# Which queue loads the cached memory of a two-layer decoder step: keys and expert blocks by SyncE, values by GpSimd

## The chip, the core and the metric

The kernel runs on one core of one Trainium2 chip. The time is the device time of one execution in microseconds (us), lower is better; 1725.54 us is the median of three runs before the change. Five engines work side by side and meet at semaphores: TensorE (PE, with its weight loads as PEld), VectorE (DVE), ScalarE (ACT), GpSimd (POOL) and SyncE (SP). SyncE computes nothing here, it only issues transfers between HBM and SBUF. Transfers are moved by the core's 16 DMA engines, and each is issued by one of the engines on a queue of its own: q1 is SyncE's in the profile, q0 GpSimd's, q10 ScalarE's.

## The reference, cut to what matters

One inference step of a two-layer decoder, in float32, for 256 prompt tokens and 8 samples of 4 new tokens each. Per layer: a mixer (gated linear recurrence), a cross-attention of 4 heads into 256 memory tokens, and a mixture of experts, with a layer norm behind each.

```python
def memory_attention(x, mem_k, mem_v, w_mq, w_mo):
    q = (x @ w_mq).reshape(bsz, T, MEM_HEADS, MEM_HD)
    s = jnp.einsum('bthd,bmhd->bhtm', q, mem_k).astype(jnp.float32) * (MEM_HD ** -0.5)
    p = jax.nn.softmax(s, axis=-1).astype(mem_v.dtype)
    o = jnp.einsum('bhtm,bmhd->bthd', p, mem_v).reshape(bsz, T, MEM_HEADS * MEM_HD)
    return o @ w_mo
```

The prompt's memory keys and values are computed from its memory tokens. Each of the 8 samples has cached keys and values of its own, 256 x 1024 floats each (1024 KB), and they are read from HBM: 8 loads of keys and 8 of values per layer. The mixture of experts has 32 experts (4 groups of 8) with gate, up and down matrices; all their weights are read once per layer.

## The kernel before, in words

The program is written engine by engine, with every wait written out. Four things about it matter here.

**Loads by SyncE.** `sync` (L373) issues nearly all loads, in one fixed order, and waits before each until its place in SBUF is free. Dense weights come in units of 2048 KB (128 rows of 16 KB) into the four slots of `W`. Behind the mixer of a layer follow the 16 loads of the cached memory (L443 to L455): 8 of keys, then 8 of values, each 128 rows of 8 KB, into six places, `KV[0]` to `KV[5]` (`HOMES` is 6), used in turn. Then follow the expert blocks (L458 on).

**Waits of the memory loads.** Keys 0 to 5 start when the mixer's last head is done. Ahead of key 6 the remaining dense units of the layer are issued. Keys 6 and 7 and values 0 to 5 each wait until the scores of one more sample are computed (`ssc`, one count per sample), since that frees a place; values 6 and 7 wait for the products of the first and second value (`pv_done`). A landing is counted per place (`kv_in0` to `kv_in5`), and `kv_loads` (L346) says how many loads a place has had when load i of layer l is there.

**The expert ring.** The weights of a layer come in 96 blocks of 2048 KB: 8 gangs of 4 experts, 12 blocks each. They go through a ring of 8 places: 0, 1, 6 and 7 are slots of `W` (those of the query weights mq0, mq1 and of the output weights mo0, mo1), 2 and 3 are `EXTRA` in scratch, which overlaps the attention's buffers, 4 and 5 are `MEMB`, which holds the prompt's memory. So blocks 0 and 1 wait for the use of mq0 and mq1, blocks 2 to 5 for the end of the attention (`oa_ready`) and two stores, blocks 6 and 7 for the last projection. Every later block waits until TensorE has used the block eight before it (`unit_done`). TensorE starts on them when the attention's projection, the norm, the routing and the gathering of the first gang's tokens are done.

**TensorE in the attention** (`attention`, L807): queries (L639), scores of the first half of the prompt (L824), scores of samples 0 to 5 (L816), scores of the second half, a turn of the probabilities (L833), scores of samples 6 and 7, prompt products (L841), the values of samples 0 to 3 (`sample_values`, L845, matmuls L852), prompt products again, the values of samples 4 to 7, and then the output projection (`project_out`, L694 and L710), with the samples' result turned in between (L881).

GpSimd (`gpsimd`, L483) issues small loads and the outputs. In the attention it clears `QM` (L585), stores the prompt's values mem_v (L587) when the mixer's filling work is done, and then waits for that store and for the attention's end before it clears accumulators (L592 to L594).

Of the kernel before, what the change touches and what calls it, by code (L numbers as in the profile page):

```python
# [57 lines left out]
def build(nc, I, O):  # L58

    _, SEQ, D = I["x_prompt"].shape  # L60
    DB, DS, _ = I["x_sample"].shape
# [26 lines left out]
    HOMES = 6  # L88
# [11 lines left out]
    with ctx:  # L100
        sems = {}

        def S(name):
            if name not in sems:
                sems[name] = ctx.enter_context(nc.semaphore(name))
            return sems[name]
# [99 lines left out]
        KV = [r.take(2 * D) for _ in range(HOMES)]  # L206
# [59 lines left out]
        def ring_order(l, n):  # L266

            return [r for r in range(RING) if l and ring_units[r] and UNIT[l - 1, ring_units[r]] % SLOTS == n % SLOTS][0] if l else n
# [45 lines left out]
        def number(stage, name=None):  # L314

            return max(n for n, j in jobs[stage] if name is None or j[1] == name) + 1
# [28 lines left out]

        def kv_loads(l, i):  # L346

            uses = [n % HOMES for n in range(2 * DB)]
            return l * uses.count(i % HOMES) + uses[:i + 1].count(i % HOMES)


        per_layer = dict(
# [7 lines left out]
        def count_at(name, l, n):  # L360

            return l * per_layer[name] + n
# [10 lines left out]
        @block.sync  # L373
        def _(sp):
            for t in range(PT_):
                sp.dma_start(X[:, t, :], I["x_prompt"][0, t * P:(t + 1) * P, :]).then_inc(S("x_in"), 16)
            sp.dma_start(X[0:NS, PT_, :], I["x_sample"].rearrange("b t d -> (b t) d")).then_inc(S("x_in"), 16)

            def used(n):

                l, name = units[n][:2]
                if name.startswith("out") or name.startswith("mo"):
                    i = 2 * l + (name[:2] == "mo")
                    sp.wait_ge(S("mix_unit"), 2 * i + int(name[-1]) + 1)
                else:
                    stage = [s for s in (("in", l), ("fill", l), ("mq", l)) if name in [j[1][1] for j in jobs[s]]][0]
                    sp.wait_ge(S("pipe_full"), number(stage, name))

            n = 0
            rm1 = None  # L390
            for l in range(DEPTH):
                end = max(UNIT[k] for k in UNIT if k[0] == l) + 1
                start = min(UNIT[k] for k in UNIT if k[0] == l)
                s_in = (I["state_hgrn"], I["state_gla"])[l][0].rearrange("b h k v -> h k b v")
                s_out = O[("hgrn_s", "gla_s")[l]][0].rearrange("b h k v -> h k b v")
                p_out = O[("hgrn_p", "gla_p")[l]][0, 0]
                def load_dense(n):

                    sp.dma_start(W[:, n % SLOTS, :], I["dense"][DENSE.index(units[n])]).then_inc(S(f"w_in{n % SLOTS}"), 16)

                def ring_done(r):

                    sp.wait_ge(S(f"unit_done{l - 1}"), rm1 * (GANGS * UNITS) + (GANGS * UNITS - RING + r + 1))

                for n in sorted(range(start, start + SLOTS), key=lambda n: ring_order(l, n)):
                    if l:
                        ring_done(ring_order(l, n))
                    load_dense(n)
                    if n == start:
                        if l:  # L410
                            ring_done(5)
                        sp.dma_start(VP, mem_src).then_inc(S("mem_in"), 16)
                if l:

                    sp.wait_ge(S("ln_done"), 9 * l)
                sp.dma_start(MIX[l]["s0"], s_in[0]).then_inc(S(f"s0_in{l}"), 16)
                early, late, s0 = slice(0, DB // 2), slice(DB // 2, DB), MIX[l]["s0"]
                n = start + SLOTS
                for h in range(HEADS):
                    while done_in_head(l, n - SLOTS) <= h:  # L420
                        used(n - SLOTS)
                        load_dense(n)
                        n += 1

                    sp.wait_ge(S("state_half"), count_at("state_half", l, h + 1))
                    sp.dma_start(s_out[h][:, early], s0[:, early]).then_inc(S("early_out"), 16)
                    sp.wait_ge(S("state_new"), count_at("state_new", l, h + 1))
                    sp.dma_start(s_out[h][:, late], s0[:, late]).then_inc(S("state_out"), 16)
                    sp.dma_start(p_out[h], MIX[l]["sf"]).then_inc(S("state_out"), 16)
                    sp.wait_ge(S("early_out"), count_at("early_out", l, 16 * (h + 1)))  # L430
                    if h + 1 < HEADS:
                        sp.dma_start(s0[:, early], s_in[h + 1][:, early]).then_inc(S(f"s0_in{l}"), 16)
                    sp.wait_ge(S("state_out"), count_at("state_out", l, 32 * (h + 1)))
                    if h + 1 < HEADS:
                        sp.dma_start(s0[:, late], s_in[h + 1][:, late]).then_inc(S(f"s0_in{l}"), 16)

                def load_unit(n, gang):

                    rows = expert_rows[n % UNITS]
                    sp.dma_start(ring_slot(l, n % RING).unsqueeze(1), rows[:, bass.ds(gang + l * GANGS, 1), :]).then_inc(S(f"ring{n % RING}_in{l}"), 16)  # L440


                for i in range(2 * DB):  # L443
                    if i == 0:
                        sp.wait_ge(S("rms"), count_at("rms", l, HEADS))
                    elif i == HOMES:
                        while n < end:
                            used(n - SLOTS)
                            load_dense(n)
                            n += 1  # L450
                    if HOMES <= i < HOMES + DB:
                        sp.wait_ge(S("ssc"), count_at("ssc", l, i - HOMES + 1))
                    elif i >= HOMES + DB:
                        sp.wait_ge(S("pv_done"), count_at("pv_done", l, i - HOMES - DB + 1))
                    sp.dma_start(KV[i % HOMES], I["memory"][l, i]).then_inc(S(f"kv_in{i % HOMES}"), 16)  # L455


                for r in range(RING):  # L458
                    if ring_units[r]:
                        used(UNIT[l, ring_units[r]])  # L460
                    elif not ring_units[:r].count(None):

                        sp.wait_ge(S("memk_out"), 16 * (l + 1))
                        sp.wait_ge(S("memv_out"), 16 * (l + 1))
                        sp.wait_ge(S("oa_ready"), count_at("oa_ready", l, TT))
                    load_unit(r, 0)
                sp.wait_ge(S("rounds_known"), count_at("rounds_known", l, 1))
                rm1 = sp.value_load(rounds[0:1, 0:1], min_val=0, max_val=ROUNDS - 1)


                with sp.Fori(0, rm1 * (GANGS // 2) + (GANGS // 2 - 1)) as ii:
                    for n in range(2 * UNITS):
                        sp.wait_ge(S(f"unit_done{l}"), ii * (2 * UNITS) + (n + 1))
                        load_unit(n + RING, (ii * 2 + (n + RING) // UNITS) % GANGS)
                for n in range(2 * UNITS - RING):
                    sp.wait_ge(S(f"unit_done{l}"), rm1 * (GANGS * UNITS) + ((GANGS - 2) * UNITS + n + 1))
                    load_unit(n + RING, GANGS - 2 + (n + RING) // UNITS)
# [5 lines left out]
        def _(pool):  # L483
# [52 lines left out]
            for l in range(DEPTH):  # L536
# [48 lines left out]
                pool.memset(QM, 0.0).then_inc(S("qm_zero"), 1)  # L585
                pool.wait_ge(S("pipe_free"), number(("fill", l)))
                pool.dma_start(O["mem_v"][l, 0].rearrange("(i p) h d -> p i (h d)", p=P), VP).then_inc(S("memv_out"), 16)  # L587


                pool.wait_ge(S("memv_out"), 16 * (l + 1))  # L590
# [18 lines left out]
        def _(pe):  # L609
# [197 lines left out]
            def attention(l):  # L807
# [37 lines left out]
                def sample_values(b):  # L845

                    n = DB + b
                    pe.wait_ge(S(f"kv_in{n % HOMES}"), 16 * kv_loads(l, n))
                    values = KV[n % HOMES].rearrange("p (i d) -> p i d", i=MT_)
                    for i in range(MT_):  # L850
                        for h in range(MH):
                            last = mm(ps[h * NS:(h + 1) * NS, 4, 0:MHD], QM[:, b, i * MH + h, :], values[:, i, h * MHD:(h + 1) * MHD],  # L852
                                      start=(b == 0 and i == 0), stop=(b == DB - 1 and i == MT_ - 1))
                    last.then_inc(S("pv_done"), 1)
# [16 lines left out]
                for b in range(DB // 2):  # L871
                    sample_values(b)
# [780 lines left out]
```

## Time and profile before

| | |
|---|---|
| median of three runs | 1725.54 us (1725.3 to 1726.26) |
| the profiled execution: its own time, its span | 1727.07 us, 1725.4 us |
| mean granted TensorE clock | 0.927 |
| busy: PE, DVE, ACT, POOL | 84%, 22%, 14%, 6% of the span |
| moved by DMA | 535.12 MB, mean 310 GB/s |
| bytes on q1 (SyncE), q10 (ScalarE), q0 (GpSimd) | 522.08, 6.29, 5.88 MB |
| SyncE's waits for the scores of a sample (L455 <- L816) | 91.3 us in 16 waits |

The profile is of one execution. Its span runs from the first to the last instruction; the execution's own time holds a little more. An instruction that issues a transfer is short; the time to landing is a figure of its own. A group's idle time is what stood before its instructions, with the engine or transfer that ended it. The chain that ended last is followed back from the end: a piece called DMA is time in which the work waited for a landing. The granted clock is the share of TensorE's full 2.4 GHz.

### The profile page before, as it was taken

The page shows a single profiled execution, that of the slowest core. Times are in us where ns is not written, and L with a number is a line of the kernel's source. Part 1 is how long each engine was busy: PE and PEld are TensorE (multiplying, and loading weights), DVE is VectorE, ACT ScalarE, POOL GpSimd, SP SyncE. Part 2 cuts the span into 40 slices and gives each one's busy share as a digit, 9 for nine tenths or more (in the row PEclk, how much of TensorE's full clock was granted, in tenths as well). Part 3 has the DMA queues.
Part 4 walks back from the last instruction along what each step waited for, and adds up shares of the span by engine and source line. Part 5 has one row for each costly group of instructions (what it writes and reads, how often), then busy time and mean ns, then how long its engine had stood idle before and what let it go on. Part 6 is the DMA issues. An engine that isn't in the chain of part 4 may idle for free.

```text
span 1725.4 us, 21191 instructions
## 1 busy us (share of the span) xinstructions
PE 1441.7 (84%) x8882; PEld 735.0 (43%) x8882; DVE 378.4 (22%) x898; ACT 240.2 (14%) x470; POOL 111.7 (6%) x260
## 2 busy tenths in 40 slices
PE   8999999999777686677799999999997667776873
PEld 6675547553322132223476555475543213221320
DVE  1045430151100110111410343401511011101105
ACT  2222201111100000000122221012101000000100
POOL 5222000000000000000002130000000000000000
PEclk9999999999988889888899999999999888988887
DMA  8333545959999999999623253548789999999993
GB/s 311 147 125 124 175 162 225 397 232 404 426 428 428 428 428 428 429 427 428 270 98 127 96 175 137 190 195 356 303 332 428 427 428 428 428 429 427 428 428 125
DMA packets 59629, 535.12 MB, mean 310 GB/s; under 512 B 5454, under 2 KB 22894, under 8 KB 26672
## 3 DMA queue, kind: packets, MB, share of 16 engines
q1 hardware_dynamic: 55904, 522.08, 73.3%
q0 software_dynamic: 1936, 5.88, 1.1%
q10 hardware_dynamic: 1728, 6.29, 1.1%
q8 instruction: 45, 0.74, 0.2%
q14 instruction: 16, 0.13, 0.0%
HBM read 521.75 MB, written 12.49 MB: 310 GB/s over the span
## 4 chain that ended last, share of the span: by engine, by line
PE 48%; DMA 46%; DVE 3%; ACT 2%; issue 1%; SPq 0%; POOL 0%; ACTq 0%; DVEq 0%
DMA W<-in_experts 44%; PE ps L639 13%; PE ps L694 6%; PE ps L673 6%; PE ps L956 5%; PE ps L654 2%; PE ps L936 2%; PE ps L794 1%; PE ps L615 1%; DMA scr<-in_memory 1%; PE ps L727 1%; PE ps L632 1%; PE ps L824 1%; PE ps L710 1%; PE ps L816 1%
## 5 line engine op out<-in xcount | busy, mean ns | idle before, releaser
L956 PE MATMUL ps<-W,scr 128*32 128x512 f32 x1536 | 226.9, 728 | 101.6 <-DMA W<-in_experts 99.6
L639 PE MATMUL ps<-XT,W 128*128 128x288 f32 x896 | 227.2, 416 | 3.4 <-ACT XT L1051 2.1
L639 PEld LDWEIGHTS ps<-XT,W 128*128 128x128 f32 x896 | 173.6, 195 | 53.7 <-ACT XT L1051 2.9
L1558 DVE TENSOR_TENSOR scr<-scr,ps 128x512 f32<-128x512 f32 x16 | 11.0, 689 | 711.5 <-PE ps L956 711.5
L936 PE MATMUL ps<-scr,X 128*128 128x128 f32 (+1 forms) x864 | 160.7, 316 | 0.3 <-DVE scr L1510 0.3
L956 PEld LDWEIGHTS ps<-W,scr 128*32 128x32 f32 x1536 | 48.6, 123 | 253.9 <-DMA W<-in_experts 156.0
L956 PE MATMUL ps<-scr 128*32 128x512 f32 x768 | 108.3, 692 | 57.9 <-DMA scr<-in_experts 57.9
L936 PEld LDWEIGHTS ps<-scr,X 128*128 128x128 f32 (+1 forms) x864 | 124.4, 196 | 55.2 <-issue 21.0
L956 PE MATMUL ps<-MEMB,scr 128*32 128x512 f32 x768 | 101.3, 667 | 28.3 <-DMA MEMB<-in_experts 28.3
L673 PE MATMUL ps<-W,MEMB 128*128 128x512 f32 x256 | 113.4, 596 | 1.3 <-ACT MEMB L1078 0.8
L919 PE MATMUL ps<-scr 128*128 128x512 f32 x144 | 79.7, 667 | 3.1 <-ACT scr L1229 2.3
L956 PEld LDWEIGHTS ps<-scr 128*32 128x32 f32 x768 | 24.0, 119 | 134.7 <-DMA scr<-in_experts 88.6
L673 PEld LDWEIGHTS ps<-W,MEMB 128*128 128x128 f32 x256 | 47.6, 190 | 57.5 <-issue 54.8
L956 PEld LDWEIGHTS ps<-MEMB,scr 128*32 128x32 f32 x768 | 24.3, 117 | 90.9 <-issue 69.5
L1538 DVE TENSOR_TENSOR scr<-scr,ps 128x512 f32<-128x512 f32 x72 | 49.4, 687 | 52.1 <-PE ps L919 51.8
L1221 ACT ACT_TABLE_LOAD x16 | 20.5, 1283 | 272.3 <-PE ps L956 272.3
L694 PE MATMUL ps<-W,XT 128*128 128x512 f32 x128 | 57.0, 601 | 0.0
L694 PE MATMUL ps<-W,scr 128*128 128x512 f32 x128 | 55.9, 595 | 0.7 <-DVE scr L1385 0.7
L1213 ACT ACTIVATE scr<-ps 128x512 f32<-128x512 f32 x18 | 10.8, 597 | 287.9 <-PE ps L956 275.0
L919 PEld LDWEIGHTS ps<-scr 128*128 128x128 f32 x144 | 26.0, 212 | 53.8 <-issue 32.9
L654 PE MATMUL ps<-W,XT 128*128 128x512 f32 x96 | 42.0, 593 | 1.2 <-ACT scr L1076 1.2
L1229 ACT ACTIVATE scr<-ps 128x1024 f32<-128x1024 f32 x16 | 16.4, 1024 | 169.8 <-PE ps L956 169.8
(286 smaller groups left out, 1238.3 us busy)
## 6 DMA issues: line engine op xcount, KB each, us to landing
W<-in_experts SPq DMA_DIRECT2D x96, 2048.0 KB, 35.5
scr<-in_experts SPq DMA_DIRECT2D x48, 2048.0 KB, 35.9
MEMB<-in_experts SPq DMA_DIRECT2D x48, 2048.0 KB, 32.9
W<-in_dense SPq DMA_DIRECT2D x33, 2048.0 KB, 8.9
scr<-in_memory SPq DMA_DIRECT2D x32, 1024.0 KB, 10.7
out_gla_s<-scr SPq DMA_DIRECT2D x8, 512.0 KB, 3.0
GB<-in_ln_g ACTq DMA_DIRECT2D x6, 512.0 KB, 4.7
GB<-in_ln_b ACTq DMA_DIRECT2D x6, 512.0 KB, 5.8
```

The costliest lines, as they stand in the source:

```text
L615: mm(ps[:, bank, :], ones[:], X[:, 0, 0:HALF] if what is None else what, start=True, stop=True)
L632: last = tr(bank[:, k * P:k * P + ROWS[t]], X[0:ROWS[t], t, (4 * h + k) * P:(4 * h + k + 1) * P], ident[0:ROWS[t], 0:ROWS[t]])
L639: last = mm(bank[:, 0:NT], w[:, k, c * P:(c + 1) * P], XT[:, k, :], start=(k == 0), stop=(k == KC - 1))
L654: last = mm(bank[:, :], XT[:, k, cols(c)], w[:, k, :], start=(k == 0), stop=(k == KC - 1))
L673: last = mm(bank, memT[:, k, c * P:(c + 1) * P], w[:, k, :], start=(k == 0), stop=(k == KC - 1))
L694: last = mm(ps[:, 2 * t + j, :], src[:, k, cols(t)], w[j][:, k, :], start=(k == 0), stop=(k == KC - 1))
L710: last = mm(ps[q * NS:(q + 1) * NS, 4, 0:D // 4], src[:, k, SEQ:NT], w[q // 2][:, k, q % 2 * (D // 4):(q % 2 + 1) * (D // 4)], start=(k == ...
L919: last = mm(ps[:, 7 - n % 2, :], PWT[:, cols(t)], Y[:, j * HALF:(j + 1) * HALF], start=True, stop=True)
L936: last = mm(ps[:, k // 4, (k % 4) * P:(k % 4 + 1) * P], pairs_of_x(t)[:, k // 2, :, k % 2], PG[0:ROWS[t], t, :, :].rearrange("p j c -> p ( ...
L956: last = mm(ps[j * CAP:(j + 1) * CAP, bank, :], x[:, k, j * CAP:(j + 1) * CAP], w[:, j, i, c * HALF:(c + 1) * HALF], start=(part % 4 == 0 ...
L1221: fn(SG, ps[:, 2, :], ACT.Silu).then_inc(S(f"sg{l}"), 1)
L1538: ins = tt(a, a, ps[:, bank, :], ALU.add)
```

## The change

The keys (loads 0 to 7) and the expert blocks stay on SyncE. The values (loads 8 to 15) are issued by GpSimd, behind its store of mem_v, with the same waits as before and on semaphores of their own, `values_in0` to `values_in5`. `kv_loads` counts keys and values apart. SyncE's expert loop now follows directly on key 7.

```diff
         def kv_loads(l, i):
 
-            uses = [n % HOMES for n in range(2 * DB)]
-            return l * uses.count(i % HOMES) + uses[:i + 1].count(i % HOMES)
+            first = i // DB * DB
+            uses = [n % HOMES for n in range(first, first + DB)]
+            return l * uses.count(i % HOMES) + uses[:i - first + 1].count(i % HOMES)
...
-                for i in range(2 * DB):
+                for i in range(DB):
                     if i == 0:
                         sp.wait_ge(S("rms"), count_at("rms", l, HEADS))
                     elif i == HOMES:
@@ -448,10 +449,8 @@
                             used(n - SLOTS)
                             load_dense(n)
                             n += 1
-                    if HOMES <= i < HOMES + DB:
+                    if HOMES <= i:
                         sp.wait_ge(S("ssc"), count_at("ssc", l, i - HOMES + 1))
-                    elif i >= HOMES + DB:
-                        sp.wait_ge(S("pv_done"), count_at("pv_done", l, i - HOMES - DB + 1))
                     sp.dma_start(KV[i % HOMES], I["memory"][l, i]).then_inc(S(f"kv_in{i % HOMES}"), 16)
...
                 pool.dma_start(O["mem_v"][l, 0].rearrange("(i p) h d -> p i (h d)", p=P), VP).then_inc(S("memv_out"), 16)
+                for i in range(DB, 2 * DB):
+                    if i < HOMES + DB:
+                        pool.wait_ge(S("ssc"), count_at("ssc", l, i - HOMES + 1))
+                    else:
+                        pool.wait_ge(S("pv_done"), count_at("pv_done", l, i - HOMES - DB + 1))
+                    pool.dma_start(KV[i % HOMES], I["memory"][l, i]).then_inc(S(f"values_in{i % HOMES}"), 16)
...
                     n = DB + b
-                    pe.wait_ge(S(f"kv_in{n % HOMES}"), 16 * kv_loads(l, n))
+                    pe.wait_ge(S(f"values_in{n % HOMES}"), 16 * kv_loads(l, n))
```

## Rows read from the trace of the kernel before

**Rows 1.** The page's part 4, the chain that ended last, by line.
```profile
DMA W<-in_experts 44%; PE ps L639 13%; PE ps L694 6%; PE ps L673 6%; PE ps L956 5%; PE ps L654 2%; PE ps L936 2%; PE ps L794 1%; PE ps L615 1%; DMA scr<-in_memory 1%; PE ps L727 1%; PE ps L632 1%; PE ps L824 1%; PE ps L710 1%; PE ps L816 1%
```
**Rows 2.** Stretches: engines' busy us, then granted clock, DMA share, GB/s.
```profile
274.00:280.00 6.00, 6.00 (x26) 4.69 (x26) 0.23 (x1) 0.41 (x1) 0.00 (x0) 1.00 1.06 449
298.40:326.00 27.60, 24.86 (x306) 18.22 (x298) 5.88 (x12) 9.21 (x24) 0.00 (x0) 1.00 1.01 414
371.50:388.70 17.20, 15.39 (x87) 9.73 (x89) 7.60 (x35) 1.01 (x3) 0.00 (x0) 1.00 0.01 1
388.70:824.00 435.30, 327.97 (x2072) 121.73 (x2064) 52.35 (x95) 35.05 (x47) 0.00 (x0) 0.89 1.00 426
```
**Rows 3.** The chain in order of time: start us, us, what ended the piece.
```profile
315.48 10.29 DMA scr<-in_memory
...
326.89 7.06 PE ps L694 x16
...
386.59 7.07 PE ps L956 x64
...
1193.91 1.93 PE ps L852 x16
1195.84 7.74 PE ps L694 x16
```
**Rows 4.** SyncE's timeline, layer 0: start us, us, what it issued.
```profile
297.20 18.60 SPq L455 DMA_DIRECT2D scr<-in_memory  x10
315.85 0.90 SPq L440 DMA_DIRECT2D W<-in_experts  x2
```
**Rows 5.** Shorter stretches, columns as in rows 2.
```profile
258.50:281.00 22.50, 21.50 (x93) 16.67 (x92) 0.23 (x1) 3.74 (x8) 0.72 (x1) 1.00 0.93 373
...
297.20:298.40 1.20, 1.20 (x28) 0.76 (x24) 0.44 (x2) 0.66 (x3) 0.00 (x0) 1.00 0.24 27
...
313.50:326.00 12.50, 10.53 (x148) 7.12 (x152) 0.00 (x0) 1.86 (x4) 0.00 (x0) 1.00 1.02 423
```
**Rows 6.** TensorE's timeline in the attention of layer 0, idle time in brackets.
```profile
296.07 5.39 PE L816 MATMUL ps<-scr 128*32 128x256 f32 x96
...
305.92 1.93 PE L816 MATMUL ps<-scr 128*32 128x256 f32 x32
...
313.49 3.66 PE L852 MATMUL ps<-scr 128*32 128x256 f32 x64 [0.78 <-DVE scr L1456]
317.08 3.84 PE L841 MATMUL ps<-scr,MEMB 128*128 128x128 f32 x32
...
323.33 1.07 PE L852 MATMUL ps<-scr 128*32 128x256 f32 x16 [0.55 <-DMA scr<-in_memory]
325.82 1.07 PE L852 MATMUL ps<-scr 128*32 128x256 f32 x16 [1.41 <-DMA scr<-in_memory]
```
**Rows 7.** The page's part 6, transfers issued: KB each, median us to landing.
```profile
W<-in_experts SPq DMA_DIRECT2D x96, 2048.0 KB, 35.5
```
**Rows 8.** DMA from 250 to 300 us: queue q0, and the issues with us to landing.
```profile
q0 software_dynamic: 272, 1.05, 5.1%
...
W<-in_dense SPq DMA_DIRECT2D x3, 2048.0 KB, 17.2
...
out_mem_v<-MEMB POOLq DMA_DIRECT2D x1, 1024.0 KB, 19.7
...
GB<-in_ln_b ACTq DMA_DIRECT2D x1, 512.0 KB, 20.0
```
**Rows 9.** GpSimd's timeline and waits around the attention of layer 0.
```profile
259.51 0.72 POOL L587 DMA_DIRECT2D out_mem_v<-MEMB  x1 [8.39 <-ACT MEMB L1082]
...
POOL scr L592 <- ACT XT L1200: 74.7, 1, 74.7
```
**Rows 10.** GpSimd's two stores of mem_k (L577), 1024 KB each: landing.
```profile
DMA to landing us min/median/max: 4.8/5.4/6.1
```
**Rows 11.** A stretch of layer 1's attention, columns as in rows 2.
```profile
1194.00:1196.00 2.00, 2.00 (x17) 0.73 (x18) 0.00 (x0) 0.03 (x1) 0.00 (x0) 0.50 0.96 410
```

## The prediction

> **What bounds the kernel now.** I read the chain that ended last, by line, first: almost half of it is the landing of expert blocks, 1% that of the cached memory (`in_memory`), nearly all the rest TensorE [rows 1]. So two stages matter to this change: the expert loop, which it may start better supplied, and the cross-attention in front of it, where the values are loaded.
>
> The expert loop is bound by transfers. In layer 0 from 388.7 to 824.0 us the DMA engines are fully busy at 426 GB/s [rows 2]: 185.4 MB, which is 88 blocks of 2048 KB (184.5 MB), so 88 of the layer's 96. The other 8 fill the ring beforehand, and from 371.5 to 388.7 the engines stand still at 1 GB/s [rows 2]: **the ring is full 17 us before the first block is given back**. TensorE takes its first block at 386.59 [rows 3], and a slot comes free only when it has been used. The end of the loop therefore follows the start of TensorE's first unit, not the landing of blocks 0 and 1.
>
> The cross-attention, in its second half, is bound by transfers too. SyncE issues keys 6 and 7 and all eight values from 297.2 us, and blocks 0 and 1 at 315.85, behind the last value [rows 4]. From 313.5 to 326 the engines are fully busy at 423 GB/s [rows 5]. TensorE waits for value 6 until 323.33 and value 7 until 325.82 (0.55 and 1.41 us idle), then goes on at once with the output projection, L694 [rows 6]. In the chain this is the 10.29 us piece ended by the last value, with L694 at 326.89 [rows 3]; layer 1 has the same pattern. A microsecond added to the last value's landing is a microsecond added to all that follows.
>
> **The change, part by part.** *Keys stay on SyncE.* Same issues, same waits.
>
> *Blocks 0 and 1 move forward.* They no longer stand behind the values' waits on `ssc` and `pv_done`. What SyncE still waits for (the key waits on `ssc` 1 and 2, the use of mq0 and mq1) is over early: mq0 and mq1 are used up before any score is computed, and the scores of six samples start at 296.07 and take 5.39 us together, 0.9 each [rows 6]. So key 7 goes out at 298.1 and blocks 0 and 1 at about 298.6 and 299.0 (0.43 us each [rows 4]) instead of 315.85 and 316.3: 17 us earlier.
> What this gains is nothing: the ring was full 17 us early already. The blocks 2 to 7 wait for the attention's end and the last projection as before, so they move with TensorE and keep those 17 us.
> What it costs: two blocks are 4096 KB = 4.194 MB [rows 7]; at 423 GB/s [rows 5], **9.9 us of a stretch that has no idle transfer time**. They come in front of or between the values, and the last value lands later by whatever of them is moved before it.
>
> *Values move to GpSimd's queue.* They are then on queue q0 beside the blocks on q1, and the question is how two queues share. The trace has one such meeting: the store of mem_v on q0 (1 MB) at 259.5, beside three dense units on q1 (6 MB) and two norm loads on q10 (1 MB together). The store took 19.7 us, the later norm load 20.0 [rows 8]. If every queue moves one row in turn (16 KB on q1, 4 KB on q0 and q10), 1 MB of 4 KB rows is through after 256 rows of each, 6.3 MB; at 373 GB/s [rows 5] that is 16.9 us. The measured 19.7 is near it, so a row at a time is what I take. That a row is the unit is also in the packets: q0 has 272 for 1.05 MB [rows 8], the 256 rows of 4 KB and 16 small ones.
>
> With 8 KB value rows beside 16 KB block rows, values get a third while the blocks last. Data flows from 298.4 on, 1.2 us after the first issue [rows 4, 5]. A load of 1024 KB (1.049 MB, one unit) takes 2.48 us at 423 GB/s. From some 300.7 (the first value's issue at 299, GpSimd's 0.7 us and about 1 us until data flows) q1 holds about 1.1 units of keys and 4 of blocks. The keys share equally: 2.2 units, 5.4 us, so key 7 lands near 308 instead of by 306.9, when its products now start without a wait [rows 6]; that 1.2 us delays the softmax and is hidden behind the later waits. The blocks then take 6 units at two thirds, to 321. By then 3.1 of 8 values are in; the other 4.9 need 12.2 us, to about 333. The direct sum says the same: 10 units from 298.4 end at 323.2 and the last value lands 2.6 us behind that, 14 units end at 333.1, and 2.6 us behind it is **335.7 against 325.8: +9.9 us**. So it is for every share in which the blocks end first (0.61 for the values: 8 units against 5.1), the engines never being idle. The backlog holds: value 7 is issued after the second value's products, near 316, with 5 MB still queued.
>
> *GpSimd's own side.* Eight issues per layer of about 0.72 us, as the store's, on an engine that waits idle for 74.7 us there [rows 9]; behind them stand only the waits for mem_v and the attention's end, and the clearing of ACC, later than all values. This idle time hides them; without it they would cost 8 x 0.72 = 5.8 us per layer. The two 1 MB stores of mem_k on this queue land in 4.8 and 6.1 us [rows 10], so a landing on it can differ by 0 to 1.3 us per layer, and I take 0, since the last value is behind a backlog. The separate semaphores cost nothing.
>
> *TensorE's clock.* In layer 1, behind the same two waits for values, the granted clock was 0.50 (the 1.2 GHz level) from 1194 to 1196 [rows 11]; value 7's products took 1.93 us instead of 1.07, the projection's first 16 matmuls 7.74 instead of 7.06 [rows 3, 6]. That is 1.5 us, paid now in layer 1 alone. The added idle time lies mainly before value 2 and value 3 (316 to 325), with 3.8 us of prompt products behind it. So layer 0 may pay too (+1.5) or layer 1 no more (-1.5); I take 0.
>
> *Sum.* 2 layers x 9.9 = 19.8 us, on the profiled execution's own 1727.07: 1746.9. That execution is 1.5 above the median of 1725.54, so the median goes to **1745.4**. No change and any change within 0.2% (3.5 us) can't be told apart here.
>
> **The rivals.**
> 1. *The forecast's neighbours:* two queues together move more (449 GB/s over 274 to 280 with a store among them [rows 2]): the 14.68 MB take 32.7 us instead of 34.7, +7.9 per layer, 1741. Or the clock and landing terms both go the wrong way, 2 x 2.8 more, 1751.
> 2. *Values served first:* q0 gets all eight value rows that an engine moves of one load in a turn (128 rows over 16 engines, 64 KB) against one block row of 16 KB, a share of 0.8, or it gets everything. Then blocks wait, but so does key 7 on q1: four values first are 9.9 us, so it lands near 315 (with a share of 0.8 near 316) and its products end at 316 to 317 instead of 307.9. Everything up to the values' products then starts 8.4 to 9.3 us later, 322 to 323 instead of 313.49; from there the work alone is 3.66 for four values, 3.84 prompt products and 3.7 for four values [rows 6], to 333 or 334, or 335 where value 7, issued in the middle of it, lands last, against 326.9 now: +6 to +8 per layer, 1738 to 1741. Against it: the store, whose 16 rows per engine in one turn would have been through in some 5 us of shared time, not 19.7. The Trainium skill (DMA: Bandwidth & Descriptors, Queues, rings and completion order) says that an engine goes round its queues a packet at a time and calls 9 to 17 descriptors typical of one, which would make this rival the likelier; the trace, with q0's packets of one row, does not bear it out.
> 3. *GpSimd's descriptors come late.* If VectorE's work held up every issue, at most its 5.88 us of busy time in the stretch [rows 2] would be added per layer: 1757. For it: nothing in these rows; against: the backlog. The Trainium skill (SBUF — State Buffer, section SBUF: two separate sides) states that such transfers starve while VectorE runs certain copies; no run here shows it.
> 4. *Not slower, even faster:* the bandwidth ceiling belongs to the one queue, and two queues lift it. All 14.68 MB would have to pass in the 24.8 us that the present 10.49 MB need, 592 GB/s; beyond that point the two waits, 1.96 us per layer, shrink as well: 1721.6 to 1725.5. Against it: 449 is the best row.
> 5. *The blocks don't really move*, something still holding SyncE: 1725.5. The issues in rows 4 show nothing that would.
>
> **How the numbers follow.** Forecast with its neighbours (1741 to 1751) 0.78, rival 2 0.09, rival 3 0.06, rival 4 0.04 (mostly faster), rival 5 0.03. The range runs from rival 2's lower end, 1738, to just above the forecast's upper end, 1752; left out are rivals 4 and 5 and most of rival 3, about 0.12. Faster 0.03, same 0.04, slower 0.93.
>
> **What would show it.** Right: SyncE's first two block issues near 299, not 316; eight loads on q0 per layer, landing in some 7 us for the first and over 15 for the middle ones; L852 waiting about 10 us more per layer for values; L694 beginning near 336.7; 423 GB/s kept until 334; the first unit near 396.5 and the loop after it as long as before. Wrong: L694 near 327 with the blocks landing later than 334 (values served first at no cost to the keys), a rate well above 430 in the stretch, or an expert loop that ends earlier relative to its first unit, which would mean the two blocks were needed sooner than I read.

## The result and the profile after

The changed kernel is slower: 1749.22 us median of 4 runs (1746.68 to 1752.35) against 1725.42, ratio 1.0145, 95% interval 1.0125 to 1.0166. Timed again, beside the experiments, it was 1743.33 (4 runs) against 1726.47 (19 runs), ratio 1.0101, interval 1.0087 to 1.0116. The forecast of 1745.4 lies between the two medians. The profiled execution took 1746.70 us, with a span of 1745.0 (before: 1727.07 and 1725.4), so the two traces differ by 19.6 us; where those are is shown first. Line numbers of the changed kernel are 5 higher in TensorE's program: L852 is now L857, L694 is L699.

SyncE's timeline in layer 0, where [rows 4] had ten loads and then the blocks at 315.85:

```profile
294.86 1.19 SPq L454 DMA_DIRECT2D scr<-in_memory  x2
296.09 1.04 SPq L441 DMA_DIRECT2D W<-in_experts  x2
342.39 0.80 SPq L441 DMA_DIRECT2D scr<-in_experts  x2
```

Blocks 0 and 1 do go out right behind key 7. The values are on GpSimd's timeline, here the first two and the last two, with what each waited for in brackets:

```profile
296.85 0.56 POOL L592 DMA_DIRECT2D scr<-in_memory  x1 [38.97 <-PE ps L821]
297.72 0.53 POOL L592 DMA_DIRECT2D scr<-in_memory  x1 [0.31 <-PE ps L821]
...
312.55 0.53 POOL L592 DMA_DIRECT2D scr<-in_memory  x1 [6.18 <-PE ps L857]
318.72 0.53 POOL L592 DMA_DIRECT2D scr<-in_memory  x1 [5.64 <-PE ps L857]
```

TensorE's timeline from the values' products to the output projection, to be held against [rows 6]:

```profile
311.15 1.07 PE L857 MATMUL ps<-scr 128*32 128x256 f32 x16 [0.78 <-DVE scr L1461]
316.46 1.93 PE L857 MATMUL ps<-scr 128*32 128x256 f32 x16 [4.24 <-DMA scr<-in_memory]
320.79 1.93 PE L857 MATMUL ps<-scr 128*32 128x256 f32 x16 [2.40 <-DMA scr<-in_memory]
323.31 1.84 PE L857 MATMUL ps<-scr 128*32 128x256 f32 x16 [0.59 <-DMA scr<-in_memory]
325.08 3.84 PE L846 MATMUL ps<-scr,MEMB 128*128 128x128 f32 x32
328.85 3.01 PE L857 MATMUL ps<-scr 128*32 128x256 f32 x48
333.27 1.07 PE L857 MATMUL ps<-scr 128*32 128x256 f32 x16 [1.41 <-DMA scr<-in_memory]
334.27 7.13 PE L699 MATMUL ps<-W,XT 128*128 128x512 f32 x16
```

Before, the first four values needed no wait at all, and the last two (6 and 7) were waited for; now values 1, 2 and 3 are each waited for, and of the last two only value 7. The idle times, 8.64 us against 1.96, do not add up to the loss, since the products between these waits are slower (1.93 us instead of 1.07), and the granted clock says why. Stretches, columns as in [rows 2]:

```profile
298.00:330.00 32.00, 24.00 (x242) 16.37 (x234) 5.71 (x12) 7.36 (x18) 3.42 (x7) 0.84 1.01 422
...
316.00:318.00 2.00, 1.54 (x16) 0.59 (x16) 0.00 (x0) 0.00 (x0) 0.00 (x0) 0.50 1.00 418
...
328.00:330.00 2.00, 2.00 (x33) 1.45 (x35) 0.00 (x0) 0.95 (x2) 0.00 (x0) 1.00 1.02 422
...
380.00:397.00 17.00, 15.19 (x93) 9.57 (x95) 6.74 (x30) 1.01 (x3) 0.00 (x0) 1.00 0.00 1
397.00:833.00 436.00, 327.84 (x2076) 121.54 (x2072) 52.33 (x95) 35.04 (x47) 0.00 (x0) 0.89 1.01 427
```

From 298 to 330 the DMA engines are full, at 422 GB/s: no more than the 423 of [rows 5], for 4.19 MB more. From 316 on the clock is at 0.50, the 1.2 GHz level, after TensorE had stood idle; that costs nothing in this trace, because by 328 it is back at 1.00 and the landing of value 7 at 333.2 decides. From 380 to 397 the engines are idle again, 17 us, and the expert loop behind it is what it was: 427 GB/s.

The chain in order of time, layer 0 and then layer 1:

```profile
297.72 18.69 DMA scr<-in_memory
...
318.72 14.50 DMA scr<-in_memory
...
394.05 7.07 PE ps L961 x64
...
1198.51 15.13 DMA scr<-in_memory
1213.68 1.07 PE ps L857 x16
1214.75 7.06 PE ps L699 x16
```

One piece of 10.29 us for a value's landing [rows 3] has become two, 18.69 and 14.50. The measure that I use from here on is the time from the start of the samples' scores to the start of the output projection, read from TensorE's timeline in each trace; beside it stands the time from there to the first expert unit.

| kernel (all in us) | layer 0 | layer 1 | projection to first unit, layers 0 and 1 |
|---|---|---|---|
| before | 30.75 | 31.63 | 59.77, 60.81 |
| changed | 40.54 | 40.45 | 59.78, 60.25 |
| changed, second trace | 40.44 | 40.63 | 59.78, 60.13 |
| hold_eight | 30.64 | 30.54 | 59.78, 60.13 |
| blocks_on_sp | 40.55 | 40.39 | 59.78, 60.13 |
| one_block | 35.69 | 35.76 | 59.77, 60.13 |
| hold_two | 41.34 | 41.35 | 61.30, 61.91 |
| half_rows | 40.68 | 40.82 | 59.79, 60.13 |
| block_early | 30.74 | 30.69 | 59.77, 60.14 |
| eight_places | 28.36 | 28.36 | 59.78, 60.12 |

In the changed kernel these stretches are 9.79 and 8.82 us longer. The rest of the 19.6 us is the sum of small differences of both signs elsewhere: the scores of layer 0 start 2.34 us earlier, the way from layer 0's first unit to layer 1's scores is 2.6 longer, and nothing else is over 1.3.

### The profile page after: what moved, and what is told of

Its sections match the earlier page's. It is cut to its first block, busy times and chain, and to the rows that moved or that the text cites. A ratio compares the mean times of both kernels' runs of the same rounds, so it can differ in the third digit from the quotient of the medians.

```text
span 1745.0 us, 21191 instructions
## 1 busy us (share of the span) xinstructions
PE 1450.5 (83%) x8882; PEld 739.3 (42%) x8882; DVE 378.1 (22%) x898; ACT 240.0 (14%) x470; POOL 119.7 (7%) x276
## 4 chain that ended last, share of the span: by engine, by line
DMA 48%; PE 46%; DVE 2%; ACT 2%; issue 1%; SPq 0%; POOL 0%; ACTq 0%; DVEq 0%
DMA W<-in_experts 44%; PE ps L644 13%; PE ps L678 6%; PE ps L699 6%; PE ps L961 5%; DMA scr<-in_memory 4%; PE ps L659 2%; PE ps L941 2%; PE ps L620 2%; PE ps L799 1%; PE ps L732 1%; PE ps L637 1%; PE ps L715 1%; PE ps L900 0%; ACT XT L1056 0%
## 5 line engine op out<-in xcount | busy, mean ns | idle before, releaser
L961 PE MATMUL ps<-W,scr 128*32 128x512 f32 x1536 | 218.7, 705 | 94.6 <-DMA W<-in_experts 92.7
L941 PE MATMUL ps<-scr,X 128*128 128x128 f32 (+1 forms) x864 | 166.0, 324 | 0.0
L941 PEld LDWEIGHTS ps<-scr,X 128*128 128x128 f32 (+1 forms) x864 | 128.3, 202 | 55.3 <-issue 23.1
L961 PE MATMUL ps<-MEMB,scr 128*32 128x512 f32 x768 | 107.3, 701 | 28.2 <-DMA MEMB<-in_experts 28.2
L699 PE MATMUL ps<-W,scr 128*128 128x512 f32 x128 | 55.9, 595 | 0.7 <-DVE scr L1390 0.7
L699 PE MATMUL ps<-W,XT 128*128 128x512 f32 x128 | 56.3, 595 | 0.0
## 6 DMA issues: line engine op xcount, KB each, us to landing
scr<-in_memory POOLq DMA_DIRECT2D x16, 1024.0 KB, 19.7
```

Of the source, the lines that this page charges most:

```text
L699: last = mm(ps[:, 2 * t + j, :], src[:, k, cols(t)], w[j][:, k, :], start=(k == 0), stop=(k == KC - 1))
L941: last = mm(ps[:, k // 4, (k % 4) * P:(k % 4 + 1) * P], pairs_of_x(t)[:, k // 2, :, k % 2], PG[0:ROWS[t], t, :, :].rearrange("p j c -> p ( ...
L961: last = mm(ps[j * CAP:(j + 1) * CAP, bank, :], x[:, k, j * CAP:(j + 1) * CAP], w[:, j, i, c * HALF:(c + 1) * HALF], start=(part % 4 == 0 ...
```

## The experiments

Theory A is the prediction's: the loss is 4.19 MB per layer moved ahead of the last value, in a stretch that has no idle transfer time, and the earlier start of blocks 0 and 1 is worth nothing. Theory B puts the loss down to GpSimd's queue itself. Theory C says that any traffic on q1 starves q0.

**The changed kernel again.** 

> The changed kernel once more, timed beside the runs below. Theory A (blocks 0 and 1, 4.19 MB per layer, are moved ahead of the last value in a stretch without idle transfer time): 1745 to 1752 us, as the four runs of it so far. It also shows whether the two groups of times seen there (1746.7 and 1752) come back.

1743.33 us (1742.0 to 1746.04), a little under the 1745 to 1752 expected. The attention's stretches repeat within 0.2 us, but not by the same path. TensorE's timeline in layer 0:

```profile
325.51 5.50 PE L846 MATMUL ps<-scr,MEMB 128*128 128x128 f32 x32
330.94 3.74 PE L857 MATMUL ps<-scr 128*32 128x256 f32 x64
```

Here the low clock lasted into the prompt products (5.50 us instead of 3.84), and values 4 to 7 then ran on without the last wait: the dip used that wait up, and the stretch is still 40.44 us. The two groups of times did not come back; runs of one kernel differ by several us (one_block, below, by 13.7). The ten traces show where part of this lies: from layer 0's first expert unit to layer 1's scores, the same work in all, they take between 775.3 (this one) and 784.3 us (hold_two); the changed kernel's first trace took 780.2. Why is left open.

**hold_eight: values on GpSimd, blocks behind the last value.**

```diff
+                sp.wait_ge(S("pv_done"), count_at("pv_done", l, DB))
                 for r in range(RING):
                     if ring_units[r]:
                         used(UNIT[l, ring_units[r]])
```

> The values stay on GpSimd's queue, but SyncE waits for the last value's products before it issues block 0. Theory A (the cost is the blocks' bytes ahead of the last value): back to the kernel before, 1724 to 1727 us, TensorE waiting about 2 us per layer for values again. Theory B (the cost is GpSimd's queue itself: slower issue or landing): the loss stays, 1740 us or more. If both have a part, the time lies between and says how much is the queue's.

1727.12 us, ratio 1.0009, interval 1.0000 to 1.0018: back at the kernel before. TensorE's timeline has the two old waits:

```profile
311.38 3.66 PE L858 MATMUL ps<-scr 128*32 128x256 f32 x64 [0.78 <-DVE scr L1462]
...
321.14 1.07 PE L858 MATMUL ps<-scr 128*32 128x256 f32 x16 [0.46 <-DMA scr<-in_memory]
323.61 1.07 PE L858 MATMUL ps<-scr 128*32 128x256 f32 x16 [1.40 <-DMA scr<-in_memory]
```

0.46 and 1.40 us, where [rows 6] had 0.55 and 1.41. So eight 1 MB loads per layer, issued by GpSimd instead of SyncE, cost at most 0.2%; theory B falls.

**blocks_on_sp: the kernel before, with blocks 0 and 1 ahead of the values on the one queue.**

```diff
                     sp.dma_start(KV[i % HOMES], I["memory"][l, i]).then_inc(S(f"kv_in{i % HOMES}"), 16)
+                    if i == DB - 1:
+                        for r in range(2):
+                            used(UNIT[l, ring_units[r]])
+                            load_unit(r, 0)
...
-                for r in range(RING):
+                for r in range(2, RING):
```

> The kernel before, all loads on SyncE's one queue, but blocks 0 and 1 issued directly behind key 7 and ahead of the values. Theory A: the same loss without GpSimd's queue, 2 x 9.9 us, about 1745 us; the first value's products start near 318 instead of 313.5 in layer 0, the last value lands 9.9 us later. Theory B (GpSimd's queue): no loss, 1725 us.

1749.23 us, ratio 1.0128 (1.0112 to 1.0144): the whole loss, with GpSimd's queue out of it. TensorE's timeline shows how one queue serves the same bytes:

```profile
316.02 1.94 PE L856 MATMUL ps<-scr 128*32 128x256 f32 x16 [5.56 <-DMA scr<-in_memory]
318.42 1.94 PE L856 MATMUL ps<-scr 128*32 128x256 f32 x16 [0.46 <-DMA scr<-in_memory]
...
333.37 1.07 PE L856 MATMUL ps<-scr 128*32 128x256 f32 x16 [1.40 <-DMA scr<-in_memory]
334.37 7.13 PE L698 MATMUL ps<-W,XT 128*128 128x512 f32 x16
```

The first value comes at 316.02, behind both blocks, the later ones follow 2.5 us apart, and the last at 333.37, 0.1 us from the changed kernel's 333.27. The order differs, the sum does not.

**one_block: the changed kernel, with block 1 behind the last value.**

```diff
                 for r in range(RING):
+                    if r == 1:
+                        sp.wait_ge(S("pv_done"), count_at("pv_done", l, DB))
                     if ring_units[r]:
```

> The changed kernel with block 0 alone moved forward; block 1 waits for the last value's products. Theory A (bytes ahead of the last value): half the loss, 2.10 MB at 423 GB/s = 5.0 us per layer, about 1735 us. Theory C (any block on q1 beside the values starves q0, whatever its size): most of the loss stays, above 1740 us.

1736.66 us, ratio 1.0075 (1.0045 to 1.0105); the stretch is 35.69 us, 4.94 longer than before for 2.10 MB (the forecast was 5.0). In layer 1 it is 35.76, 5.1 above block_early's 30.69. The four runs reach from 1731.4 to 1745.1, so it is the stretches that decide: the cost is in proportion to the bytes, and theory C falls.

**half_rows: the changed kernel, with rows of 8 KB for blocks 0 and 1.**

```diff
-                    load_unit(r, 0)
+                    if r < 2:
+                        for half in (slice(0, 2 * D), slice(2 * D, 4 * D)):
+                            sp.dma_start(ring_slot(l, r)[:, half], expert_rows[r][:, l * GANGS, half]).then_inc(S(f"ring{r}_in{l}"), 16)
+                    else:
+                        load_unit(r, 0)
```

TensorE's wait for these two places counts 16 more.

> The changed kernel with blocks 0 and 1 each loaded by two transfers with rows of 8 KB instead of one with rows of 16 KB. Theory A with rows in turn: values and blocks now share equally, so the second value is there some 4 us earlier (its products near 312 instead of 316.5 in layer 0) and blocks 0 and 1 land some 4 us later, but the last value lands at the same time: about 1746 us, unchanged. If the queues share by bytes or by transfers: no wait moves.

1745.77 us (2 runs), ratio 1.0116 (1.0098 to 1.0134). TensorE's timeline:

```profile
312.59 1.07 PE L861 MATMUL ps<-scr 128*32 128x256 f32 x16 [0.33 <-DMA scr<-in_memory]
317.58 1.59 PE L861 MATMUL ps<-scr 128*32 128x256 f32 x16 [3.91 <-DMA scr<-in_memory]
322.57 1.94 PE L861 MATMUL ps<-scr 128*32 128x256 f32 x16 [3.40 <-DMA scr<-in_memory]
...
333.45 1.07 PE L861 MATMUL ps<-scr 128*32 128x256 f32 x16 [0.66 <-DMA scr<-in_memory]
```

The second value is there 3.9 us earlier than in the changed kernel (312.59 against 316.46), the last at the same time (333.45 against 333.27), and the slowest of the blocks' transfers took 26.6 us to land instead of 22.6. The size of a row sets how two queues share, as rows in turn would have it: beside rows of 8 KB the values' products start 5.0 us apart, twice the 2.5 us that a value took alone on one queue (blocks_on_sp). The Trainium skill (DMA: Bandwidth & Descriptors, Queues, rings and completion order) has the engines go round by packets, and calls 9 to 17 descriptors typical of one. The trace agrees with going round by packets if a packet is one row: in the changed kernel, from 297 to 340 us, q0's 8.39 MB are counted as 1152 packets, 1024 rows of 8 KB and 16 small ones per load. How many descriptors a row makes, no run here shows.

**hold_two: the changed kernel, with the blocks held to their old moment.**

```diff
+                sp.wait_ge(S("pv_done"), count_at("pv_done", l, 2))
                 for r in range(RING):
```

> The changed kernel with blocks 0 and 1 held until the second value's products, which is where they were issued before the change, but there behind the values on the same queue. Theory A with rows in turn (16 KB of a block against 8 KB of a value): at that point about 2.4 values are still to be moved, and at a third of the rate they need nearly as long as with the blocks ahead: 1741 to 1746 us. If the queues were served by age, or q0 first: 1725 to 1728 us.

1757.18 us, ratio 1.0180 (1.0164 to 1.0195): worse than the change, and worse than expected. SyncE's timeline, and then TensorE's:

```profile
312.66 0.81 SPq L441 DMA_DIRECT2D W<-in_experts  x2
```

```profile
320.36 1.07 PE L858 MATMUL ps<-scr 128*32 128x256 f32 x16 [1.26 <-DMA scr<-in_memory]
327.75 1.93 PE L858 MATMUL ps<-scr 128*32 128x256 f32 x16 [6.32 <-DMA scr<-in_memory]
332.73 1.94 PE L858 MATMUL ps<-scr 128*32 128x256 f32 x16 [3.04 <-DMA scr<-in_memory]
334.59 8.65 PE L700 MATMUL ps<-W,XT 128*128 128x512 f32 x16
```

The blocks are issued at the same point of the program as before the change, yet value 6 now lands some 7 us after value 5 and value 7 another 5 us after that: on one queue the values were ahead, on two queues a block issued later overtakes them. Value 6's products start 7.4 us behind value 5's, three times the 2.5 us of a value alone, as a third of the rate gives with rows of 8 KB beside rows of 16 KB. That is the expected part, about 9.7 us of the stretch's 10.6. What was not expected is the clock. Here the long idle time lies directly ahead of the last value, and two later stretches, columns as before, show what follows:

```profile
333.00:336.00 3.00, 3.00 (x18) 1.23 (x11) 0.00 (x0) 0.38 (x1) 0.00 (x0) 0.50 0.02 5
...
396.00:399.00 3.00, 3.00 (x16) 0.68 (x20) 0.71 (x2) 0.00 (x0) 0.00 (x0) 0.50 0.00 0
```

The last value's products and the projection's first 16 matmuls run at the low level (1.94 and 8.65 us instead of 1.07 and 7.13), 2.4 us. The clock is at 0.50 again when the first expert units run, 8.65 us instead of 7.07 in layer 0 and 8.60 in layer 1, with which the whole loop starts later. This is not peculiar to hold_two. The chain in order of time has it in after_again, where the same kernel's first trace took 7.07:

```profile
394.40 8.48 PE ps L961 x64
```

Of the twenty first units (two layers in ten traces) eight took 8.46 to 8.77 us and twelve 7.07 or 7.08: the slow ones are both layers of after_again, hold_two and eight_places, and layer 0 of blocks_on_sp and one_block. So two traces of one kernel differ in it, and what decides it is open. Against block_early's trace, 33.1 us shorter, the two stretches are 21.3 us longer, the ways to the first units 3.3 and these units 3.1; the other 5.4 us lie behind these units, in stretches that scatter by several us between the traces.

**block_early: the kernel before, with block 0 in the idle stretch.**

```diff
                             load_dense(n)
                             n += 1
+                        used(UNIT[l, ring_units[0]])
+                        load_unit(0, 0)
...
-                for r in range(RING):
+                for r in range(1, RING):
```

> The kernel before, with block 0 issued ahead of key 6 as soon as mq0 is used, where the DMA engines are idle (281 to 297 us in layer 0), so it displaces nothing. Theory A (the ring is full 17 us before TensorE takes the first block, so an earlier block gains nothing): 1725 us, no change. Rival (earlier blocks do help the expert loop, and in the change this gain was only outweighed): 2 x 5 us faster, 1716 us.

1725.47 us (11 runs), ratio 1.0002, interval 0.9990 to 1.0015. SyncE's timeline:

```profile
273.85 0.33 SPq L440 DMA_DIRECT2D W<-in_experts  x1
294.62 18.61 SPq L457 DMA_DIRECT2D scr<-in_memory  x10
313.27 0.44 SPq L440 DMA_DIRECT2D W<-in_experts  x1
```

Block 0 goes out some 39 us earlier than before, counted from the scores' start, at no cost to anyone, and nothing is gained. So there was no gain in the change that the loss outweighed.

**eight_places: what the theory says would help.** The kernel before, with keys 6 and 7 and values 6 and 7 in mq0's slot, which is empty from the end of the queries to block 0.

```diff
+        def place(l, i):
+            n = i % DB
+            return KV[n] if n < HOMES else W[:, UNIT[l, "mq0"] % SLOTS, (n - HOMES) * 2 * D:(n - HOMES + 1) * 2 * D]
...
-                    if HOMES <= i < HOMES + DB:
-                        sp.wait_ge(S("ssc"), count_at("ssc", l, i - HOMES + 1))
-                    elif i >= HOMES + DB:
-                        sp.wait_ge(S("pv_done"), count_at("pv_done", l, i - HOMES - DB + 1))
-                    sp.dma_start(KV[i % HOMES], I["memory"][l, i]).then_inc(S(f"kv_in{i % HOMES}"), 16)
+                        used(UNIT[l, "mq0"])
+                    if i >= DB:
+                        sp.wait_ge(S("ssc"), count_at("ssc", l, i - DB + 1))
+                    sp.dma_start(place(l, i), I["memory"][l, i]).then_inc(S(f"kv_in{i % DB}"), 16)
...
+                sp.wait_ge(S("pv_done"), count_at("pv_done", l, DB))
                 for r in range(RING):
```

TensorE's program reads the same places and counts.

> All loads on SyncE's queue, as before the change, but with two places more: keys 6 and 7, and later values 6 and 7, lie in the slot of mq0, which is free from the end of the queries until block 0. So keys 6 and 7 are loaded in the idle stretch ahead of the scores, and every value waits for one sample's scores only; block 0 waits for the last value's products. Theory A (the last value's landing sets the end of the attention, and the start of blocks 0 and 1 sets nothing): the two waits for values, 2.0 us per layer, go, and layer 1's 1.5 us at the lower clock with them: 1720 to 1722 us. Rival: the blocks' later start or another wait takes it back: 1725 us or more.

1719.96 us (8 runs), ratio 0.9962, interval 0.9948 to 0.9975: 6.5 us faster than the kernel before. SyncE's timeline, then TensorE's:

```profile
273.56 0.97 SPq L458 DMA_DIRECT2D W<-in_memory  x2
294.33 4.64 SPq L458 DMA_DIRECT2D scr<-in_memory  x6
304.17 1.19 SPq L458 DMA_DIRECT2D W<-in_memory  x2
321.69 0.80 SPq L444 DMA_DIRECT2D W<-in_experts  x2
```

```profile
310.61 3.66 PE L856 MATMUL ps<-scr 128*32 128x256 f32 x64 [0.78 <-DVE scr L1460]
...
321.56 7.13 PE L698 MATMUL ps<-W,XT 128*128 128x512 f32 x16
```

2.1 MB of keys move in a stretch that was idle, all values are issued by 305.4, and no product waits for a value; the stretch is 28.36 us in both layers, 2.39 and 3.27 shorter than before. Blocks 0 and 1 go out at 321.69, about 28 us after the scores start instead of 20, and the time from the projection to the first unit does not change: a later start costs as little as an earlier one gains. In this trace the first units of both layers ran at the low clock (8.77 us instead of 7.07), so its gain stands in spite of them.

## Why the prediction was right, point by point

**What bounds the two stages.** Right. The loop follows TensorE's first unit, shown from both sides: block 0 earlier by 39 us gains nothing (block_early), both blocks later by over 8 us lose nothing up to that unit (eight_places). The last value's landing sets the end of the attention: where the waits went, the stretch shrank by the 1.96 us of idle time and more.

**The term of 9.9 us per layer.** Measured 9.79 in layer 0 and, in layer 1, 8.82, where the trace before held 0.86 of low clock in its last products (1.93 us instead of 1.07); against the 30.7 us of an undisturbed stretch (block_early, 30.69) it is 9.8 there too. The rate did stay at the present level (422 GB/s), so of the forecast's neighbours the faster one did not occur.

**How the queues share.** The forecast took one row in turn, from the store's 19.7 us. The blocks were to be through by 321, 22 us after the second one's issue at 299; their landings took 15.7 and 22.6 us. Half_rows and hold_two bear the rule out in both directions. Rival 2, values first, is refuted by the first landings: value 1 was late by over 4 us, and the keys by 0.4 us at most, where the rival had 8.4 to 9.3. Two signs of the forecast failed. The first value was to land in some 7 us and took 12.2, the second 18.7: for these the prediction ended at their last bytes, though it gave the last value 2.6 us behind them; the rest of the difference is open. TensorE was to wait some 10 us more per layer for values and waited 6.7 more in layer 0, the remainder being mostly products at the low clock. Neither moves the sum, which hangs on the last value's landing.

**Key 7.** The forecast had it 1.2 us late, hidden behind later waits. From the start of the scores to the values' products the changed kernel takes 17.42 us in layer 0, as before, and 17.62 in layer 1 instead of 17.41 (17.41 and 17.79 in its second trace): late by 0.4 us at most, and hidden as forecast.

**GpSimd's side.** Right: nothing (hold_eight, at most 0.2%). Rival 3, late descriptors, finds no sign here. Its issues took 0.53 us, not 0.72. Value 7 was issued at 318.72, some 5 us later than the forecast's order of events would put it in this trace, because value 1 came later than it had counted; the backlog covered that as well, since the engines stayed full up to 330.

**TensorE's clock.** Taken as 0, between +1.5 and -1.5 in each layer. Layer 0 paid nothing (7.13 us for the projection's first 16 matmuls, as before); in layer 1 the dip that the trace before had at value 7 was gone (1.07 and 7.06 us instead of 1.93 and 7.74), 1.5 us less. The dip moved to where it is covered, behind values 1 to 3. What the forecast had no term for is the clock at the first expert units, which was low in both layers of the second trace and in neither of the first.

**The sum.** 19.8 us forecast; 9.79 + 8.82 in the two stretches and 0.7 more saved at the projection of layer 1 make 17.9, the rest of the trace's 19.6 is scatter elsewhere; the medians moved by 23.8 in the first measurement and 16.9 in the second. With such scatter, how near a median comes to 1745.4 is in part luck; the stretches, 9.8 us longer in each layer against an undisturbed one, are the test that the term of 9.9 passed.

## What to carry to other kernels

A load that is moved forward is paid for where it then runs: before moving it, look up whether the DMA engines are idle there, and whether anyone waits for the load at its old place; a ring that is full 17 us before its first use gains nothing from an earlier block. One queue is also an order: splitting it in two took away the protection that the earlier load had against the later one (10.6 us per layer in hold_two), and rows of 16 KB beside rows of 8 KB got twice the share. Idle transfer time ahead of a full stretch is worth looking for, and a slot that is empty there is enough to use it (6.5 us here).

## What the runs showed of the hardware beyond that

Loads issued by GpSimd, 1 MB each with rows of 8 KB, kept the engines as full as SyncE's (422 GB/s with both queues at work), and moving eight of them there changed the time by a ratio of 1.0009. Waits of 6.32 and 3.04 us directly ahead of the projection (hold_two) cost more than their own length, 2.4 us at the low clock in the last products and the projection, while the changed kernel's waits of 4.24, 2.40 and 0.59 us, with 3.84 us of prompt products and a landing behind them, left the projection at 7.13 us. The same work in the same kernel ran at either level of the clock: the first expert units took 7.07 us in one trace of the changed kernel, 8.48 and 8.77 in the other.
